# A five-block transformer kernel: causal attention in head pairs, half-width level products, statistic sums closed on TensorE

## The edit

The causal attention now takes 16 steps of one head pair and one query block each. The two heads' score products stand next to each other on TensorE, on rows 0 to 63 and 64 to 127, into two of three rotating banks; the value products of the two heads alternate, into the lower and the upper 64 partitions of one bank instead of two. The transposes of the two heads are separate, before and after a filler piece, through one bank. Convolution taps are six a step instead of two, and the layer norm's parts move to other step numbers. In "o1" and "o2" and the feed-forward "m3" VectorE adds up seven squares, one product with ones takes their sum, and a second product, into the same bank, takes the eighth square; the final norm does the same. The squares of "m3" go to PSUM banks instead of SBUF. The scores of the memory attention's first head wait for one tile of Q each instead of all four. In the gated linear attention, each level's product takes only the later half of each block's columns, 64 of 128, read with a stride, and the mask and the predicated copy are half as wide; the diagonal product keeps its width.

```diff
--- before.py
+++ after.py
@@ -58,11 +58,10 @@
 POSTS = ["o1", "o2", "m3"]
 MLPS = ["m3", "f0", "f1"]
 ATTS = [("fox", 32), ("mem", 16), ("dif", 32)]
-FOX_LAG = 2
-FOX_S, FOX_T, FOX_O = (4, 5), 0, (1, 2)
+FOX_S, FOX_T, FOX_O = (4, 5, 2), 0, 1
 FRONT_TAPS = 14
 OUT_BANKS = (3, 6, 7, 4, 0, 1, 2, 5)
-OUT_FILL = 28
+OUT_FILL = 17
 DIF_T, DIF_O, DIF_F = 4, (5, 6), 7
 U_BANKS = (7, 6, 7, 7)
 U_READ = {2: 0, 3: 1, 5: 2, 8: 3}
@@ -71,16 +70,16 @@
 Z_BANKS = (3, 4, 6, 7)
 E_BANKS = (5, 2)
 COUT_BANKS = (0, 1, 2, 6, 3, 4, 5, 7)
-TAPS = 2
-MK_READ = (7, 15)
-MV_READ = (21, 27)
-LN_SUM = (12, 17)
-LN_STAT = (14, 19)
-LN_XC = 15
-LN_SQ = {15: (0, 1), 16: (2, 3)}
-LN_RSQRT = 19
-LN_NORM = 20
-LN_AFF = 21
+TAPS = 6
+MK_READ = (2, 5)
+MV_READ = (9, 13)
+LN_SUM = (6, 9)
+LN_STAT = (7, 10)
+LN_XC = 8
+LN_SQ = 8
+LN_RSQRT = 10
+LN_NORM = 11
+LN_AFF = 11
 FAMILIES = {
 
     "ah": each(["m1", "mm", "m2", "m3", "b", "f0", "c", "f1"], "ah", 8),
...
@@ -292,15 +291,18 @@
         MSQ = TMP[:, 4:6, :].rearrange("p t (h n) -> p (t h) n", n=NMEM)
         U = Yf[:, 0:4 * UW].rearrange("p (c n) -> p c n", c=4)
         CUM = TMP[0:8, 5, :]
-        YTAIL = Yf[:, 2560:2560 + 2 * S].rearrange("p (t n) -> p t n", n=S)
+        YTAIL = Yf[:, 0:2 * S].rearrange("p (t n) -> p t n", n=S)
         GV = MIX[:, 8:16, :].rearrange("p (t a) n -> p t (a n)", a=2)
         BC = MIX[:, 16:20, :]
         UT = Y[:, 0:4, :]
         BANDS = MIX[:, 17:20, :].rearrange("p t n -> p (t n)")
 
 
+        FP = [Y[:, 5:8, :], TMP[:, 0:3, :]]
+        FT = [TMP[:, 6:8, :], GT[:, 2:4, :]]
+
         def fox_steps():
-            return [(h, qt, P * (qt + 1)) for h in range(8) for qt in range(TT)]
+            return [(p, qt, P * (qt + 1)) for p in range(4) for qt in range(TT)]
 
         def mem_steps():
             return [(h, qt, NMEM) for h in range(4) for qt in range(TT)]
@@ -406,8 +408,10 @@
                     last.then_inc(sem(f"{p}_statc"), 1)
 
             def post_stat(p):
-                pe.wait_ge(sem(f"{p}_ysum"), nth(f"{p}_ysum", 8))
-                mm(B[7][:], ONES[:], SUM, start=True, stop=True).then_inc(sem(f"{p}_ystat"), 1)
+                pe.wait_ge(sem(f"{p}_ysum"), nth(f"{p}_ysum", 7))
+                mm(B[7][:], ONES[:], SUM, start=True, stop=False)
+                pe.wait_ge(sem(f"{p}_ysq"), nth(f"{p}_ysq", 8))
+                mm(B[7][:], ONES[:], TMP[:, 5, :], start=False, stop=True).then_inc(sem(f"{p}_ystat"), 1)
 
             def attention(p, scores, values, o_place):
                 a = ATT[p]
...
@@ -557,43 +558,54 @@
             pe.wait_ge(sem("cum_mid"), nth("cum_mid", 1))
             pe.wait_ge(sem("cum_low"), nth("cum_low", 1))
             fox = fox_steps()
-            for i in range(len(fox) + FOX_LAG + 1):
+
+            def fox_transposes(j, half):
+                if j == 0 and half == 0:
+                    pe.wait_ge(sem("m1_v_read"), nth("m1_v_read", 4))
+                else:
+                    pe.wait_ge(sem("fox_tcopy"), nth("fox_tcopy", 2 * j + half))
+                pe.wait_ge(sem("fox_probs"), nth("fox_probs", 2 * j + half + 1))
+                for kb in range(fox[j][2] // P):
+                    last = nc.tensor.transpose(B[FOX_T][:, kb * P:(kb + 1) * P], FP[half][:, j % 3, kb * P:(kb + 1) * P], IDENT[:])
+                last.then_inc(sem("fox_trans"), 1)
+
+            for i in range(len(fox) + 3):
                 if i < len(fox):
-                    h, qt, kl = fox[i]
-                    if i >= 2:
-                        pe.wait_ge(sem("fox_exp"), nth("fox_exp", i - 1))
-                    bank = B[FOX_S[i % 2]]
-                    r = slice((h % 2) * 64, (h % 2) * 64 + 64)
-                    mm(bank[:, 0:kl], Q[r, h // 2, qt * P:(qt + 1) * P], K[r, h // 2, 0:kl], start=True, stop=False)
-                    mm(bank[:, 0:kl], BF[0:72, 3 + h, :], CUM3[:, 0:kl], start=False, stop=False)
-                    mm(bank[:, kl - P:kl], BF[:, 0, :], BF[:, 1, :], start=False, stop=True).then_inc(sem("fox_scores"), 1)
+                    p, qt, kl = fox[i]
+                    if i == 1:
+                        pe.wait_ge(sem("m1_v_read"), nth("m1_v_read", 3))
+                    if i:
+                        pe.wait_ge(sem("fox_exp"), nth("fox_exp", 2 * i - 1))
+                    banks = [B[FOX_S[(2 * i + half) % 3]] for half in range(2)]
+                    for half in range(2):
+                        r = slice(64 * half, 64 * half + 64)
+                        mm(banks[half][:, 0:kl], Q[r, p, qt * P:(qt + 1) * P], K[r, p, 0:kl], start=True, stop=False)
+                    for half in range(2):
+                        mm(banks[half][:, 0:kl], BF[0:72, 3 + 2 * p + half, :], CUM3[:, 0:kl], start=False, stop=False)
+                        mm(banks[half][:, kl - P:kl], BF[:, 0, :], BF[:, 1, :], start=False, stop=True).then_inc(sem("fox_scores"), 1)
+                j = i - 2
+                if 0 <= j < len(fox):
+                    fox_transposes(j, 0)
                 if i >= OUT_FILL:
                     next(out_filler, None)
-                elif i % 4 != 3:
+                else:
                     next(filler, None)
-                j = i - FOX_LAG - 1
                 if 0 <= j < len(fox):
-                    h, qt, kl = fox[j]
-                    tile = j // 8
-                    if j % 8 == 0 and tile >= 2:
-                        pe.wait_ge(sem("fox_low"), nth("fox_low", tile - 1))
-                    pe.wait_ge(sem("fox_tcopy"), nth("fox_tcopy", j + 1))
-                    o = B[FOX_O[tile % 2]][(h % 2) * 64:(h % 2) * 64 + 64, qt * P:(qt + 1) * P]
+                    fox_transposes(j, 1)
+                j = i - 3
+                if 0 <= j < len(fox):
+                    p, qt, kl = fox[j]
+                    if j % 4 == 0 and p:
+                        pe.wait_ge(sem("fox_low"), nth("fox_low", p))
+                    pe.wait_ge(sem("fox_tcopy"), nth("fox_tcopy", 2 * j + 2))
                     for kb in range(kl // P):
-                        last = mm(o, V[:, kb, h * 64:(h + 1) * 64], TMP[:, 6 + j % 2, kb * P:(kb + 1) * P],
-                                  start=(kb == 0), stop=(kb == kl // P - 1))
+                        for half in range(2):
+                            h = 2 * p + half
+                            last = mm(B[FOX_O][64 * half:64 * half + 64, qt * P:(qt + 1) * P], V[:, kb, h * 64:(h + 1) * 64],
+                                      FT[half][:, j % 2, kb * P:(kb + 1) * P], start=(kb == 0), stop=(kb == kl // P - 1))
                     last.then_inc(sem("fox_pv"), 1)
-                j = i - FOX_LAG
-                if 0 <= j < len(fox):
-                    h, qt, kl = fox[j]
-                    if j == 0:
-                        pe.wait_ge(sem("m1_v_read"), nth("m1_v_read", 4))
-                    else:
-                        pe.wait_ge(sem("fox_tcopy"), nth("fox_tcopy", j))
-                    pe.wait_ge(sem("fox_probs"), nth("fox_probs", j + 1))
-                    for kb in range(kl // P):
-                        last = nc.tensor.transpose(B[FOX_T][:, kb * P:(kb + 1) * P], TMP[:, j % 3, kb * P:(kb + 1) * P], IDENT[:])
-                    last.then_inc(sem("fox_trans"), 1)
+                if i < 6:
+                    next(filler, None)
                 if i == LN_STAT[0]:
                     pe.wait_ge(sem("ln_sum"), nth("ln_sum", 1))
                     mm(B[7][:], ONES[:], TMP[:, 3, :], start=True, stop=True).then_inc(sem("ln_stat"), 1)
@@ -640,9 +652,13 @@
 
             quad_then_units("mq", 4, a_high, a_low, tiles_ready("m2_al"), None)
             stat("m2")
-            pe.wait_ge(sem("m2_q_read"), nth("m2_q_read", 4))
-            attention("mem", lambda st, s, bank: mm(bank[:, 0:NMEM], Q[:, st[0], st[1] * P:(st[1] + 1) * P],
-                                                    MK[:, st[0], :], start=True, stop=True),
+
+            def mem_scores(st, s, bank):
+                h, qt, kl = st
+                if h == 0:
+                    pe.wait_ge(sem("m2_q_read"), nth("m2_q_read", qt + 1))
+                return mm(bank[:, 0:NMEM], Q[:, h, qt * P:(qt + 1) * P], MK[:, h, :], start=True, stop=True)
+            attention("mem", mem_scores,
                       lambda h, kb: MV[:, kb, h * P:(h + 1) * P],
                       lambda h, qt, bank: bank[:, qt * P:(qt + 1) * P])
 
@@ -898,9 +914,13 @@
                     pe.wait_ge(sem("gla_at"), nth("gla_at", m - 1))
                 for c in range(TT):
                     cs = slice(c * P, (c + 1) * P)
-                    lhs = TMP[:, 2 + (7 * h + l - 1) % 2, cs] if l else K[:, h, cs]
-                    rhs = TMP[:, 2 + (7 * h + l - 1) % 2, cs] if l else Q[:, h, cs]
-                    last = mm(B[m % 2][:, cs], lhs, rhs, start=True, stop=True)
+                    if l == 0:
+                        last = mm(B[m % 2][:, cs], K[:, h, cs], Q[:, h, cs], start=True, stop=True)
+                    else:
+                        s = LEVELS[l - 1]
```

(128 more changed lines are left out.)

## The program it belongs to

```python
# first stack
h = rms_norm(x, g);  z = h @ w_in            # a, g, q, k, v, f
u = silu(layer_norm(causal_conv31(a * sigmoid(g))))
# forgetting attention: 8 heads of 64, query blocks of 128, keys up to the block
logits = q k^T / 8 + cum[q] - cum[k] + causal mask
att = softmax(logits) @ v
x = x + rms_norm(concat(u, att) @ w_out)
x = x + rms_norm(memory_attention(rms_norm(x), rms_norm(mem)))   # 4 heads of 128, 256 keys
x = x + rms_norm(relu(rms_norm(x) @ w_up) ** 2 @ w_down)
# second stack
x = x + concat(diff_attention(h), pool_mixer(h)) @ w_out          # 4 heads, two softmaxes of 64 each
x = x + relu(h @ w1) ** 2 @ w2
x = x + gla(h) @ w_out           # gated linear attention, 4 heads of key width 128
x = x + relu(h @ w1) ** 2 @ w2
return rms_norm(x)
```

## The kernel as it stood

| what | value |
|---|---|
| median of three runs | 1928.97 us (1926.01 to 1938.39) |
| profiled execution, its own time | 1928.3 us |
| span of the profile | 1926.5 us |
| TensorE (PE) busy | 1824.4 us, 95% |
| weight loads (PEld) busy | 1463.6 us, 76% |
| VectorE (DVE) busy | 1096.0 us, 57% |
| GpSimd (POOL) busy | 1060.5 us, 55% |
| ScalarE (ACT) busy | 447.6 us, 23% |
| mean granted TensorE clock | 0.978 of full speed |

### Profiler output for the unedited kernel

One profiled execution on the slowest core, in us unless ns is written; L12 is line 12 of the kernel. 1 busy time (PEld: TensorE's weight loads), 2 busy tenths in 40 slices (PEclk: granted clock), 3 DMA queues, 4 the chain that ended last, 5 costly groups with the idle time before them and its releaser, 6 DMA issues.

```text
span 1926.5 us, 22399 instructions
## 1 busy us (share of the span) xinstructions
PE 1824.4 (95%) x8270; PEld 1463.6 (76%) x8270; DVE 1096.0 (57%) x1209; ACT 447.6 (23%) x889; POOL 1060.5 (55%) x588
## 2 busy tenths in 40 slices
PE   7989898989999997999999999999898999999997
PEld 5866566668888886776888888887787788888885
DVE  7997636583526167427652533585766574425176
ACT  3203533540102023125220111121334321102021
POOL 7543235246666664532666666665243466666662
PEclk9989999989999998999999999999999999999998
DMA  6221112123333332311233333332121223333331
GB/s 213 88 68 53 44 55 66 45 66 99 97 94 94 98 99 77 98 55 44 88 99 98 96 92 96 98 99 79 42 70 62 66 90 97 99 99 97 93 95 44
DMA packets 45181, 161.32 MB, mean 84 GB/s; under 512 B 5152, under 2 KB 5664, under 8 KB 44976
## 3 DMA queue, kind: packets, MB, share of 16 engines
q1 hardware_dynamic: 43776, 157.31, 26.9%
q10 hardware_dynamic: 1328, 2.92, 0.4%
HBM read 158.11 MB, written 2.10 MB: 83 GB/s over the span
## 4 chain that ended last, share of the span: by engine, by line
PE 83%; DVE 12%; ACT 3%; issue 2%; DMA 0%; DVEq 0%; SPq 0%; ACTq 0%
PE bank L335 19%; PE bank L336 19%; PE bank L337 19%; PE bank L370 2%; PE bank L371 2%; PE bank L372 2%; DVE bank L1503 2%; DVE AL L1406 2%; PE bank L903 1%; PE bank L567 1%; PE bank L583 1%; PE bank L880 1%; PE bank L390 1%; PE bank L882 1%; PE bank L881 1%
## 5 line engine op out<-in xcount | busy, mean ns | idle before, releaser
L264 POOL TENSOR_SCALAR WH<-RAW 128x1024 fp32r<-128x1024 f32 x292 | 317.3, 1087 | 808.7 <-PE bank L337 384.6
L269 POOL TENSOR_TENSOR WL<-RAW,WH 128x1024 fp32r<-128x1024 f32 x292 | 743.3, 2545 | 24.4
L335 PE MATMUL bank<-AH,WH 128*128 128x512 f32 x848 | 331.5, 391 | 0.0
L335 PE MATMUL bank<-HH,WH 128*128 128x512 f32 x848 | 331.4, 391 | 0.0
L336 PE MATMUL bank<-HL,WH 128*128 128x512 f32 x848 | 330.1, 389 | 0.0
L337 PE MATMUL bank<-AH,WL 128*128 128x512 f32 x848 | 330.0, 389 | 0.0
L337 PE MATMUL bank<-HH,WL 128*128 128x512 f32 x848 | 330.0, 389 | 0.0
L336 PE MATMUL bank<-AL,WH 128*128 128x512 f32 x848 | 330.0, 389 | 0.0
L1707 DVE TENSOR_TENSOR HL<-TMP,HH 128x512 fp32r<-128x512 f32 x96 | 242.1, 2522 | 4.0 <-ACT HH L1200 0.8
L1195 ACT ACTIVATE TMP<-bank 128x512 f32<-128x512 f32 x96 | 57.3, 596 | 779.2 <-PE bank L337 739.2
L1713 DVE TENSOR_TENSOR Y<-Y,bank 128x512 f32<-128x512 f32 x72 | 49.5, 687 | 309.3 <-PE bank L337 309.3
(11 more groups left out here) (319 smaller groups left out, 2399.3 us busy)
## 6 DMA issues: line engine op xcount, KB each, us to landing
RAW<-wstream SPq DMA_DIRECT2D x292, 512.0 KB, 3.5
X<-xT SPq DMA_DIRECT2D x4, 512.0 KB, 7.2
out<-Y SPq DMA_DIRECT2D x8, 256.0 KB, 2.2
TMP<-memT ACTq DMA_DIRECT2D x1, 1024.0 KB, 7.9
MIX<-bands ACTq DMA_DIRECT2D x1, 768.0 KB, 6.9
BF<-masks ACTq DMA_DIRECT2D x1, 352.0 KB, 3.2
MIX<-pool_w ACTq DMA_DIRECT2D x1, 256.0 KB, 3.2
GM<-gla_masks ACTq DMA_DIRECT2D x1, 128.0 KB, 3.8
```

Of the source, the lines that this page charges most:

```text
L264: nc.gpsimd.tensor_scalar(WH[:, s, :, :].rearrange("p k n -> p (k n)"), RAW[:, s, :], 1.0, 1.0, ALU.mult, ALU.mult).then_inc(sem("w_high"), 1)
L269: nc.gpsimd.tensor_tensor(WL[:, s, :, :].rearrange("p k n -> p (k n)"), RAW[:, s, :], f32(WH[:, s, :, :].rearrange("p k n -> p (k n)")), A ...
L335: mm(bank, WH[:, slot, k, :], h(k), start=(k == 0), stop=False)
```

## Expected

TensorE was taken to bound the kernel nearly everywhere. Gains of 17 us in the causal attention, 3 in level products, 2.5 in statistics and 1 in memory scores sum to 23.5 us, giving 1905.5; predicted 1906 us, range 1892 to 1921.

## Timing with the edit

Run time went down by 1.3%.

The changed kernel takes 1906.23 us (1905.44 to 1907.27, four runs) against 1929.81 us for the kernel before, timed beside it: a ratio of 0.9872 [0.9839, 0.9905]. The profiled execution took 1906.31 us, with a span of 1904.5 us. Of 25 timed executions of the kernel before, six took 1938 to 1940 us and the others 1925 to 1931, so times are given as medians.

The account below looks back on a forecast made before the run.

Parts of the forecast that it names:

- Score products: half the time, 11 to 12 us in all: Causal attention: pairing heads overlaps score products, 4.5 us instead of 9.0 for 16 records at width 512, 11 to 12 us in all.
- Value products: 3 us of a possible 10: Causal attention: value products, 24.8 us, alternate between column halves; no row shows such overlap, so 3 us of 10 counted.
- Fewer stretches at the low clock, 2 us: Causal attention: steps twice as long leave more work between waits, so TensorE's clock falls less; priced at 2 us.
- VectorE nearly the bound early: Causal attention: VectorE, busy 10.5 of 12 us while convolving, nearly bounds early with six taps a step; no more than 17 us together.
- Level products, 3 us: Gated linear attention: half the columns save about 0.1 us in each of 28 products, 3 us, as weights must still load.
- Statistics behind "out" and "mo", 2.5 us: Behind "out" and "mo": the last addition of squares, 1.05 us, leaves the path; 2.5 us gained.
- First feed-forward, nothing: Feed-forward statistic: the second product eats what the dropped addition gives; 0 us.
- Memory scores, 1 us: Memory attention: the scores' earlier start gives 1 us, as VectorE must still read all tiles first.
- the final norm, nothing: Final norm's statistic: the second product eats what the dropped addition gives; 0 us.

## Afterwards

### Why the prediction was right or wrong

**The total.** 1906 us was forecast and 1906.23 us measured, with the gain placed in the right stage. That it came so close is partly luck, as several terms inside the sum were wrong and cancelled: the causal attention gave 20.6 us instead of 17, the level products nothing instead of 3, the rest 1 to 3 us instead of 3.5.

**The main cause.** Nearly all of the gain comes from the causal attention's new form: with the old attention and every other part of the change the kernel took 1926.8 us, with the new one 1906.2 us. Up to the end of the out projection TensorE's busy time fell from 166.4 to 141.5 us, 19.8 us of it because products of the two heads of a pair run at the same time in different halves of the array. From the first value projection to the end of the out projection the changed kernel takes 160.1 us; with that overlap taken away in both kinds of products and the pairs kept it takes 172.7 us (1918.4 us in all), and with the old attention 180.6. So 12.6 of 20.5 us need the overlap, which the forecast had at 14 to 15 us in its two terms (11 to 12 and 3). The other 7.9 us belong to the new step structure as a whole: 16 longer steps, three score banks, other places for taps and norm. The forecast had only 2 us for it, as a higher clock, and that step failed. Of the 7.9 us TensorE's busy time accounts for 5.1 us (166.4 to 161.3; 3.0 of them in the value products, 24.8 to 21.8) and its idle time for 2.8 us; which part of the structure does it stays open.

**Score products: half the time, 11 to 12 us in all.** The mechanism was right: the second stack's row of the same shape (4.5 us for 16 records against 9.0) forecast the new one to the tenth, and over all widths busy time fell from 27.2 to 13.5 us. What failed is to count busy time as time. With the score products issued by head again, TensorE was busy for 14.4 us more up to the end of the out projection, but that end came only 6.1 us later and the kernel took 4.0 us more by the medians: the transposes' waits for VectorE and ScalarE shrank instead, from 17.6 to 9.7 us.

**Value products: 3 us of a possible 10.** Too low as a busy time. No row before showed two column halves overlap, and the forecast took a third; the line fell from 24.8 to 13.5 us. In time it has no price of its own: with these products issued by head they still overlapped in part (17.4 us) and the out projection ended 2.4 us later. Both overlaps together gave 12.6 us. The view of the changed kernel in order of time shows pairs that start within 0.01 us of each other:

```profile
198.12 0.27 PE L604 MATMUL bank<-TMP,MIX 128*64 128x128 f32 x1
198.12 0.27 PE L604 MATMUL bank<-GT,MIX 128*64 128x128 f32 x1
198.22 0.27 PE L604 MATMUL bank<-TMP,MIX 128*64 128x128 f32 x1
198.23 0.27 PE L604 MATMUL bank<-GT,MIX 128*64 128x128 f32 x1
```

The Trainium skill's page "TensorEngine Tiling (Array Packing)", section "Tiling Modes", says that different tiles of the array can load weights and multiply in parallel, two of them where the weights have 64 columns; the trace agrees.

**Fewer stretches at the low clock, 2 us.** Wrong in its direction. The mean granted clock from the first value projection to the end of the out projection fell from 0.95 to 0.92. Behind the first 6 us of this stretch TensorE was granted the lower of its two levels (0.50 of full speed) in two spells before and in three after, and ahead of each it had been busy for 0.8 of 3 us or less. The longest of them, changed kernel (columns: stretch, length, busy us of PE, PEld, DVE, ACT and POOL, clock, DMA share, GB/s):

```profile
206.00:209.00 3.00, 0.40 (x2) 0.00 (x0) 3.00 (x2) 1.14 (x2) 2.92 (x3) 1.00 0.23 40
209.00:212.00 3.00, 0.94 (x5) 0.61 (x7) 3.00 (x3) 1.95 (x4) 2.45 (x1) 0.51 0.34 135
212.00:215.00 3.00, 2.61 (x15) 1.50 (x16) 2.55 (x7) 2.08 (x7) 0.00 (x0) 0.50 0.58 175
```

The longer steps did not leave fewer waits: those of the transposes grew from 11.0 to 17.6 us.

**VectorE nearly the bound early.** Right: from 156 to 168 us it is busy for 11.96 of 12 us while TensorE is for 8.44.

```profile
156.00:168.00 12.00, 8.44 (x55) 6.11 (x54) 11.96 (x18) 3.09 (x11) 3.39 (x2) 0.92 0.17 52
```

This fits that 24.9 us of TensorE work saved became 20.6 us of time; no run took work off VectorE, so its share in the loss is not shown.

**Level products, 3 us.** Wrong. In the gated linear attention each level's product did shorten, from 0.89 to 0.84 us, but the step from one to the next stayed at 2.28 us in both kernels (1353.05 to 1355.33 in the changed one), as the product behind it takes 0.29 instead of 0.23 us in the chain. The eight weight loads of a product take as long with 64 moving columns as with 128, as the two kernels show, before and then after:

```profile
1376.66 1.09 PEld L903 LDWEIGHTS bank<-TMP 128*128 128x128 f32 x8
```

```profile
1354.94 1.09 PEld L923 LDWEIGHTS bank<-TMP 128*128 128x128 f32 x8
```

With half the weights loaded, the loads took 0.54 us and the product 0.61, but the step still 2.20 us, as a wait of 0.36 us came in ahead of the loads, whose cause is open; the kernel's ratio to the kernel before stayed at 0.987. The forecast had rightly read from the row with one moving column that the weights keep the product from getting much shorter. The step that failed was to credit the small rest to the loop: 28 times 0.1 us became nothing. What holds the whole step at 2.28 us is not shown.

**Statistics behind "out" and "mo", 2.5 us.** The size was right, 1.1 and 1.6 us from the end of the projection to the closed statistic (2.9 to 1.8 and 3.4 to 1.8). It was mostly given back at once: the part up to the next norm's statistic took 1.8 and 0.5 us longer, and behind the out projection it did so too with the old attention kept (33.4 us instead of 31.7). There the first products of the next projection ran at a low clock in the changed kernel (0.72 from 308 to 314 us), where the same products before had full speed. Before, then after:

```profile
330.00:336.00 6.00, 6.00 (x28) 4.85 (x27) 5.93 (x6) 1.25 (x2) 3.52 (x2) 1.00 0.14 56
```

```profile
308.00:314.00 6.00, 6.00 (x21) 4.73 (x21) 4.25 (x7) 1.25 (x2) 1.41 (x2) 0.72 0.30 87
```

Why the clock fell there and not before stays open: TensorE was busy for 3.97 of the 6 us ahead of these, and before for 3.56.

**First feed-forward, nothing.** Wrong by 2.2 us, and by the traces for a reason that the forecast didn't look at: the squares moved to PSUM. Before, the last two additions of squares, both operands in SBUF, took 2.77 and 0.70 us (the first of them beside GpSimd's split). Now the one addition left reads PSUM and takes 0.61 us beside the same split. Before, then after, the split's line first and then the chain:

```profile
753.46 2.66 POOL L269 TENSOR_TENSOR WL<-RAW,WH 128x1024 fp32r<-128x1024 f32 x1
...
753.91 2.77 DVE TMP L1750
756.68 0.02 issue
756.70 0.70 DVE TMP L1750
757.40 0.04 issue
757.45 2.09 PE bank L410 x2
```

```profile
732.51 2.67 POOL L268 TENSOR_TENSOR WL<-RAW,WH 128x1024 fp32r<-128x1024 f32 x1
...
732.96 0.61 DVE TMP L1776
733.57 0.04 issue
733.61 1.13 PE bank L412 x2
734.74 1.62 PE bank L414 x2
```

The Trainium skill's page "SBUF — State Buffer", section "SBUF: two separate sides", says that a VectorE operation with two SBUF inputs and a GpSimd operation that reads SBUF lock a shared port pair against each other: the one that starts first keeps it for its whole length and the other waits. The trace agrees: the addition beside the split took 2.77 us and ended 0.56 us after it, and took 0.61 us with one operand in PSUM. No run moved the squares alone, so this cause is read from the two traces. The trade that was forecast came out: the eighth addition's 0.70 us went, and the two products take 2.75 us where the one took 2.09. Behind it, the part up to the next norm's statistic took 31.7 us instead of 33.1, which was not forecast and whose cause is open.

**Memory scores, 1 us, and the final norm, nothing.** TensorE's wait fell from 4.0 to 2.2 us, but the four reads on VectorE (2.50 us before, 2.48 after) stay on the path, and the stretch without its statistic was as long as before: 0 instead of 1. The final norm came out 0.7 us longer, no more than profiles differ by.

### What to carry to other kernels

Look for products that use only half the array, by rows or by columns, and issue those of independent heads next to each other: here that cut 52 us of TensorE time (27.2 and 24.8) to 27. Expect less of it in time than in busy time where another engine is nearly full in the same stretch: here the overlap took 19.8 us off TensorE's busy time and 12.6 us off the stretch. Before shortening the moving side of small products, see how long their weight loads take, as these stay, and where an addition stands on the path beside GpSimd, try an operand in PSUM.

### What was not expected of the hardware

With the even head's eight value records issued ahead of the odd head's eight, the odd head's first record started at 198.72 us, ahead of three of the even head's (198.82 to 199.04 us). So products of different column halves don't wait for each other's order. The Trainium skill's page "TensorE: Matmul & The Clock Gate", section "Part 3: Packing small matmuls — row/col tiling", says that products start and end strictly in program order; by the starts recorded here they don't, and the measurement decides.

Eight float32 weight loads of 64 columns took half of what eight of 128 took, 0.54 us against 1.09. But put between loads of 128 columns, they began 0.36 us after the load before them had ended, where loads of 128 columns began 0.04 us after.
